# The last down projection and the closing RMSNorm in token blocks of 384, 384 and 256, the norm's scale by a product with ones, logarithm and exponential

## What was changed

The token blocks of the last stage are 384, 384 and 256 wide (before: four of 256). Eight banks instead of six get their first half ahead of the last gated values, the first two with no wait for ScalarE; for the last hidden chunk both taps of the gate half come before those of the value half, so that Silu waits for two taps and no longer three. The sum of squares over the partitions is taken and spread in one step: a matmul with a 128 x 128 matrix of ones on facc (14 of the 16 squares, added up by GpSimd with the first), and one on the square of the last chunk, into bank 6 or 7. ScalarE turns it into 1/sqrt by logarithm and exponential, in place in PSUM. VectorE does one norm operation per addition, from chunk 4 of the next block on. In the last block it norms 12 chunks; the other four are multiplied by a copy of the scale in SBUF on GpSimd, and by the gain on ScalarE.

```diff
@@ -32,9 +32,10 @@
 
 STAT_AT, CAST_AT = 3, 6
 
-TB = 4
-TBW = 256
-FSTAT_AT, FCAST_AT = 4, 8
+FBLK = ((0, 384), (384, 384), (768, 256))
+TB = 3
+FSTAT_AT = 2
+NTAIL = 4
 
 P_CW4, P_CB, P_BA, P_BX, P_LAM, P_SCW, P_MASK, P_FCW = 0, 32, 40, 48, 56, 64, 88, 92
 P_G2 = 92 + 88 * 3
@@ -170,9 +171,7 @@
             order.append((("fn", tb, m), ()))
             if tb >= 1 and m == FSTAT_AT:
                 order.append((("fst", tb - 1), ()))
-            if tb >= 1 and m == FCAST_AT:
-                order.append((("fbc", tb - 1), ()))
-    order += [(("fst", TB - 1), ()), (("fbc", TB - 1), ())]
+    order.append((("fst", TB - 1), ()))
     return order
 
 
@@ -276,8 +275,9 @@
         upr = [at("upg", [128, W], F32, o), at("upv", [128, W], F32, o + 4128)]
         acc = [at("acg", [128, W], F32, o + 2 * 4128), at("acv", [128, W], F32, o + 3 * 4128)]
         sgf = at("sgf", [128, W], F32, o + 4 * 4128)
-        fsq = [at("fsq%d" % i, [128, TBW], F32, o + i * 1024) for i in range(4)]
-        facc = [at("facc%d" % i, [128, TBW], F32, o + 4096 + i * 1024) for i in range(2)]
+        fsq = [at("fsq%d" % i, [128, 384], F32, o + i * 1536) for i in range(4)]
+        facc = [at("facc%d" % i, [128, 384], F32, o + 6144 + i * 1536) for i in range(2)]
+        rsb = at("rsb", [128, 256], F32, o + 9216)
         slab = [at("slab%d" % i, [128, SLAB // 2], BF16, R_E + i * SLAB) for i in range(NSLOT)]
         o = R_P
         par = at("par_s", [128, NPAR], F32, o); o += ((NPAR * 4 + 31) // 32) * 32
...
@@ -376,6 +377,17 @@
 
         def dn_pair(n):
             return 2 * ((3 + n) % 4)
+
+        def fin_bank(n):
+            return (6 + n) % 8 if n < 8 else (n - 8) % 6
+
+        def fin_cols(tb, k):
+            c0, w = FBLK[tb]
+            return xr[:, k, HALO + c0:HALO + c0 + w]
+
+        def up_taps(u):
+
+            return ((0, 0), (1, 0), (0, 1), (1, 1)) if u == NFC - 1 else ((0, 0), (0, 1), (1, 0), (1, 1))
 
 
         def tensor_program(pe):
@@ -651,18 +663,18 @@
                                                  start=(cl == 0), stop=(cl == FG - 1))
                         last.then_inc(result, 1)
 
-            def fin_stats(tb):
-                pe.wait_ge(facc_done, (KC - 1) * (tb + 1))
-                if tb >= 1:
-                    pe.wait_ge(frms_done, tb)
-                stats(facc[tb % 2], 6, 2)
-
-            def fin_spread(tb):
-                pe.wait_ge(fdg_done, 2 * (tb + 1))
-                if tb >= 1:
-                    pe.wait_ge(fin_done, KC * tb)
-                spread(7, 2)
-
+            def fin_sum(tb):
+
+                w = FBLK[tb][1]
+                pe.wait_ge(facc_done, (KC - 2) * (tb + 1))
+                if tb == 0:
+                    pe.wait_ge(fin_added, 8)
+                elif tb >= 2:
+                    pe.wait_ge(fin_done, KC * (tb - 1))
+                pe.matmul(ps[:, 6 + tb % 2, 0:w], lhsT=onesf[:, :], rhs=facc[tb % 2][:, 0:w], start=True, stop=False)
+                pe.wait_ge(fsq_done, KC * (tb + 1))
+                pe.matmul(ps[:, 6 + tb % 2, 0:w], lhsT=onesf[:, :], rhs=fsq[(KC * tb + KC - 1) % 4][:, 0:w],
+                          start=False, stop=True).then_inc(result, 1)
 
             for h in range(4):
                 wait_slab(("dn", 2 * NGRP - 4 + h))
@@ -672,32 +684,31 @@
 
             def fin_part(tb, m, group):
 
+                c0, w = FBLK[tb]
                 for cl in range(FG):
-                    last = pe.matmul(ps[:, (KC * tb + m) % 6, 0:TBW],
+                    last = pe.matmul(ps[:, fin_bank(KC * tb + m), 0:w],
                                      lhsT=wd[2 * group + cl // 2][:, cl % 2, m * 128:(m + 1) * 128],
-                                     rhs=gated[(NGRP - 2 + group) % 2][:, cl, tb * TBW:(tb + 1) * TBW],
+                                     rhs=gated[(NGRP - 2 + group) % 2][:, cl, c0:c0 + w],
                                      start=(group == 0 and cl == 0), stop=(group == 1 and cl == FG - 1))
                 return last
 
 
-            for m in range(6):
-                pe.wait_ge(acc_out, 8 * NGRP - (1 if m < 3 else 0))
+            for m in range(8):
+                if m >= 2:
+                    pe.wait_ge(acc_out, 8 * NGRP - (1 if m < 5 else 0))
                 fin_part(0, m, 0)
             pe.wait_ge(gated_done, FG * NGRP)
             for tb in range(TB):
                 for m in range(KC):
                     n = KC * tb + m
-                    if n >= 6:
+                    if n >= 8:
                         pe.wait_ge(fin_added, n - 5)
                         fin_part(tb, m, 0)
                     last = fin_part(tb, m, 1)
                     last.then_inc(result, 1)
                     if tb >= 1 and m == FSTAT_AT:
-                        fin_stats(tb - 1)
-                    if tb >= 1 and m == FCAST_AT:
-                        fin_spread(tb - 1)
-            fin_stats(TB - 1)
-            fin_spread(TB - 1)
+                        fin_sum(tb - 1)
+            fin_sum(TB - 1)
 
 
         def scalar_program(act):
@@ -938,17 +949,20 @@
                         pc = P_FCW + (u if wi == 0 else NFC + u) * 3
                         act.activation(out=v3(acc[wi][:, :]), in_=ps3(3 * wi), func=AF.Copy,
                                        scale=colp(pc + 2)).then_inc(acc_out, 1)
-                    act.wait_ge(utap_done, 4 * u + 3)
+                    act.wait_ge(utap_done, 4 * u + up_taps(u).index((1, 0)) + 1)
                     if u >= 1:
                         act.wait_ge(gated_done, u)
                     act.activation(out=sgf[:, HALO:W], in_=acc[0][:, HALO:W], func=AF.Silu).then_inc(silu_done, 1)
 
-            def fin_rms(tb):
+            def fin_root(tb):
+
+                w, bk = FBLK[tb][1], 6 + tb % 2
                 act.wait_ge(result, RESULT_NO[("fst", tb)])
-                if tb >= 1:
-                    act.wait_ge(frs_done, tb)
-                act.activation(out=sm[:, 80:82], in_=ps[:, 6, 0:2], func=AF.Sqrt, scale=1.0 / D,
-                               bias=sm[:, 72:73]).then_inc(frms_done, 1)
+                ln = ps[:, bk, 0:w] if tb < TB - 1 else rsb[:, :]
+                act.activation(out=ln, in_=ps[:, bk, 0:w], func=AF.Ln, scale=1.0 / D,
+                               bias=sm[:, 72:73]).then_inc(fln_done, 1)
+                act.wait_ge(fln_done, tb + 1)
+                act.activation(out=ps[:, bk, 0:w], in_=ln, func=AF.Exp, scale=-0.5).then_inc(frs_done, 1)
 
             for tb in range(TB):
                 for m in range(KC):
@@ -960,16 +974,24 @@
                     if m == 0:
                         if tb >= 2:
                             act.wait_ge(result, RESULT_NO[("fst", tb - 2)])
-                        dst = facc[tb % 2][:, :]
+                        dst = facc[tb % 2]
                     else:
-                        if n >= 4:
-                            act.wait_ge(facc_done, (KC - 1) * tb + max(m - 4, 0))
-                        dst = fsq[n % 4][:, :]
-                    act.activation(out=dst, in_=xr[:, m, HALO + tb * TBW:HALO + (tb + 1) * TBW],
-                                   func=AF.Square).then_inc(fsq_done, 1)
+                        if m >= 5:
+                            act.wait_ge(facc_done, (KC - 2) * tb + m - 4)
+                        elif tb >= 1 and m in (1, 2):
+                            act.wait_ge(facc_done, (KC - 2) * (tb - 1) + KC + m - 4)
+                        dst = fsq[n % 4]
+                    act.activation(out=dst[:, 0:FBLK[tb][1]], in_=fin_cols(tb, m), func=AF.Square).then_inc(fsq_done, 1)
                     if tb >= 1 and m == FSTAT_AT:
-                        fin_rms(tb - 1)
-            fin_rms(TB - 1)
+                        fin_root(tb - 1)
+            fin_root(TB - 1)
+            act.wait_ge(frs_done, TB)
+            act.activation(out=rsb[:, :], in_=rsb[:, :], func=AF.Exp, scale=-0.5).then_inc(rsb_done, 1)
+            for i in range(NTAIL):
+                k = KC - NTAIL + i
+                act.wait_ge(ptail_done, i + 1)
+                act.activation(out=fin_cols(TB - 1, k), in_=fin_cols(TB - 1, k), func=AF.Copy,
+                               scale=colp(P_G3 + k)).then_inc(atail_done, 1)
 
 
         def vector_program(dve):
@@ -1230,12 +1252,13 @@
 
             def up_tap(u, s, wi):
 
+                taps = up_taps(u)
                 tap, pc = 1 - s, P_FCW + (u if wi == 0 else NFC + u) * 3
                 sh = 2 - tap
                 dve.wait_ge(raw_out, 2 * u + wi + 1)
                 dve.wait_ge(acc_out, 2 * u + wi + 1)
                 if s:
-                    dve.wait_ge(utap_done, 4 * u + wi + 1)
+                    dve.wait_ge(utap_done, 4 * u + taps.index((0, wi)) + 1)
                 dve.scalar_tensor_tensor(out=acc[wi][:, HALO:W], in0=upr[wi][:, HALO - sh:W - sh],
                                          scalar=colp(pc + tap), in1=acc[wi][:, HALO:W], op0=ALU.mult,
                                          op1=ALU.add).then_inc(utap_done, 1)
@@ -1256,9 +1279,8 @@
```

(75 more changed lines are left out.)

## The program it belongs to

```python
D_MODEL, D_FF, FFN_CONV, EPS = 2048, 5632, 3, 1e-6      # x: (2, 4096, 2048) float32

def rmsnorm(x, g):
    xf = x.astype(jnp.float32)
    y = xf * lax.rsqrt(jnp.mean(xf * xf, axis=-1, keepdims=True) + EPS)
    return (y * g.astype(jnp.float32)).astype(x.dtype)

# in reference(), after the two mixers and the output projection have been added to x
    h = rmsnorm(x, g_ffn)
    u = causal_dwconv(h @ ffn_w_up, ffn_conv_w)            # (B, S, 2*D_FF), 3 taps along the sequence
    ff_gate, ff_val = u[..., :D_FF], u[..., D_FF:]
    x = x + (jax.nn.silu(ff_gate) * ff_val) @ ffn_w_down
    return rmsnorm(x, g_final)
```

## Where the time went without the edit

| | us |
|---|---|
| the runs of before that were timed | 2009.11 and 2153.56 (median 2081.34) |
| the profiled execution, device time | 2008.76 |
| its span on the slowest core | 2007.2 |
| spans of the eight cores | 2003.5 to 2007.2 |
| TensorE busy | 1888.5 (94%) |
| VectorE busy | 1082.4 (54%) |
| ScalarE busy | 766.8 (38%) |
| GpSimd busy | 111.7 (6%) |

### One profiled run, no edit

One profiled execution on the slowest core, in us unless ns is written; L12 is line 12 of the kernel. 1 busy time (PEld: TensorE's weight loads), 2 busy tenths in 40 slices (PEclk: granted clock), 3 DMA queues, 4 the chain that ended last, 5 costly groups with the idle time before them and its releaser, 6 DMA issues.

```text
span 2007.2 us, 30680 instructions; the slowest of 8 cores (2003.5 to 2007.2 us)
## 1 busy us (share of the span) xinstructions
PE 1888.5 (94%) x11748; PEld 1152.3 (57%) x11748; DVE 1082.4 (54%) x1229; ACT 766.8 (38%) x878; POOL 111.7 (6%) x192
## 2 busy tenths in 40 slices
PE   1898899898989999999999999999999999999986
PEld 1444455454546666666666656566565665655676
DVE  4867788888762111112465463555635556365447
ACT  4569788677872111011223313132131321312243
POOL 0000000000000000000000000000000000000035
PEclk9899999999999999999999999999999999999998
DMA  9945944226435544345664425434254342543404
GB/s 258 266 121 152 189 122 105 43 43 108 80 66 104 88 75 78 64 66 89 140 121 84 84 43 106 73 75 84 45 103 77 72 85 48 101 81 67 85 1 168
DMA packets 42287, 193.65 MB, mean 96 GB/s; under 512 B 4000, under 2 KB 18592, under 8 KB 22944
## 3 DMA queue, kind: packets, MB, share of 16 engines
q0 software_dynamic: 18432, 132.65, 38.4%
q1 hardware_dynamic: 23712, 59.05, 9.3%
HBM read 315.94 MB, written 8.39 MB: 162 GB/s over the span
## 4 chain that ended last, share of the span: by engine, by line
PE 73%; DVE 11%; ACT 6%; DMA 4%; issue 4%; SPq 1%; DVEq 0%; POOL 0%; ACTq 0%; POOLq 0%
PE ps L629 30%; PE ps L391 17%; PE ps L649 12%; PE ps L582 4%; PE ps L429 3%; PE ps L466 3%; DVE xc L1052 3%; PE ps L676 2%; DVE rr L1154 2%; DMA wox<-w_o 2%; DMA xm<-xmT 1%; DVE ii L1147 1%; DMA xT<-xpT 1%; DVE hT L1088 1%; DVE ab L1032 1%
## 5 line engine op out<-in xcount | busy, mean ns | idle before, releaser
L629 PE MATMUL ps<-h2T,slab 128*128 128x342 bf16 x4128 | 600.6, 307 | 0.0
L629 PEld LDWEIGHTS ps<-h2T,slab 128*128 128x128 bf16 x4128 | 399.9, 97 | 200.5 <-issue 2.9
L429 PE MATMUL ps<-hT,slab 128*128 128x342 bf16 (+1 forms) x1456 | 235.2, 318 | 19.3 <-ACT sb_c L770 7.2
L649 PE MATMUL ps<-gated,slab 128*128 128x512 bf16 x1152 | 250.1, 379 | 0.0
L391 PE MATMUL ps<-hT,slab 128*128 128x342 bf16 x1536 | 230.4, 308 | 0.0
L1272 DVE TENSOR_TENSOR xr<-ps,xr 128x1024 f32<-128x1024 f32 x144 | 172.4, 1221 | 97.3 <-PE ps L649 96.6
L1239 DVE SCALAR_TENSOR_TENSOR acv<-upv,par_s,acv 128x1024 f32<-128x1024 f32 x88 | 112.8, 1282 | 196.7 <-ACT acv L939 196.7
L429 PEld LDWEIGHTS ps<-hT,slab 128*128 128x128 bf16 x1456 | 145.5, 101 | 108.6 <-issue 25.7
L391 PEld LDWEIGHTS ps<-hT,slab 128*128 128x128 bf16 x1536 | 149.5, 97 | 75.8
L649 PEld LDWEIGHTS ps<-gated,slab 128*128 128x128 bf16 x1152 | 112.7, 98 | 134.7
L1239 DVE SCALAR_TENSOR_TENSOR acg<-upg,par_s,acg 128x1024 f32<-128x1024 f32 x88 | 112.8, 1281 | 116.8 <-ACT acg L939 116.8
(11 more groups left out here) (142 smaller groups left out, 1868.6 us busy)
## 6 DMA issues: line engine op xcount, KB each, us to landing
slab<-w_up POOLq DMA_DIRECT2D x44, 1024.0 KB, 8.8
slab<-w_inp POOLq DMA_DIRECT2D x36, 1024.0 KB, 10.4
slab<-w_dn POOLq DMA_DIRECT2D x22, 1024.0 KB, 10.7
xt<-xw SPq DMA_DIRECT2D x16, 1024.0 KB, 6.5
xm<-xmT SPq DMA_DIRECT2D x16, 514.0 KB, 15.3
xs<-xmT SPq DMA_DIRECT2D x48, 171.0 KB, 4.6
xf<-xpT SPq DMA_DIRECT2D x16, 512.0 KB, 10.5
wst<-w_lx SPq DMA_DIRECT2D x8, 1024.0 KB, 12.3
```

The lines of the kernel that those rows point to most:

```text
L429: last = pe.matmul(ps[:, bk, 0:c1 - c0], lhsT=wv[:, k, w0:w0 + 128], rhs=hT[:, k, c0:c1], start=(k == 0), stop=(k == KC - 1))
L629: last = pe.matmul(ps[:, 3 * wi + g, 0:GW], lhsT=wv[:, k, wi * 128:wi * 128 + 128], rhs=h2T[:, g, k, :], start=(k == 0), stop=(k == KC - 1))
L649: last = pe.matmul(ps[:, d0 + nb, :], lhsT=wd[cl // 2][:, cl % 2, m * 128:(m + 1) * 128], rhs=gated[H % 2][:, cl, nb * 512:(nb + 1) * 512] ...
```

## Expected

TensorE was taken to set the last stage's pace, then VectorE, then a serial tail of 15.3 us. Gains of 3.7, 0.9, 0.9 and 4.9 less 0.4 made 10 us off 2008.8: 1999 us, 8 in 10 between 1992 and 2006.

## On the chip

The kernel needs nearly the same time, 0.33% less.

| | before | after |
|---|---|---|
| device time, median of the runs | 2009.86 us (11 runs) | 2002.52 us (12 runs) |
| ratio after to before | | 0.9967, 95% interval 0.9955 to 0.9978 |
| span of the profiled execution, slowest core | 2007.2 us | 1999.7 us |
| instructions on that core | 30680 | 30198 |

The ratio is taken over the undisturbed runs alone. It means 6.6 us less, between 4.4 and 9.0. The prediction said 10 us less and a range of 1992 to 2006.

What follows compares the result with a forecast made beforehand.

Steps and rivals of the forecast that it cites:

- The start: Ahead of the last stage: TensorE's wait for gated values 3.7 us less, plus 0.9 us, half the clock's loss, back.
- The sums: Column sums and spread in TensorE's stream become two pairs of 384-wide float32 products, 1.4 us a pair: 0.4 us worse.
- VectorE's pace: Last block: addition and 384-wide norm 0.97 us per chunk against 0.88; lag 1.5 instead of 2.4 us, 0.9 better.
- The scale: Kernel's end: last square, product, logarithm, exponential about 2.1 us, hidden behind four norm operations (2.2 us); no table load.
- The tail: From the last square on: 12 instead of 16 norm operations, then the store; 10.4 against 15.3 us, 4.9 us better.
- my constant: Kernel's end, behind the last norm operation: the last store takes 3.3 us.
- the stage's pace: Last stage up to its serial end: wait 3.7, clock 0.9 and VectorE's lag 0.9 us better, column sums 0.4 worse.

## Looking back

### Why the prediction was right in time and wrong in several of its terms

The main cause of the measured 6.7 us: TensorE ends the stage 6.0 us sooner, VectorE's last addition follows it at once instead of 2 us later (1.4 us), and the part from there to the end got 0.7 us longer, because it ends with a closing DRAIN of GpSimd (the instruction in which the engine waits until its work is done) that the change brought onto the path. Of the 6.0 us, 3.5 are less idle time ahead of the stage and 1.7 the clock that no longer falls. With the four GpSimd multiplies moved back to VectorE the stage ended 3.06 us sooner still, 9.8 us ahead of the kernel before. Point by point:

**The start: right in kind, one term too small.** I had counted that TensorE waits 3.7 us less for the last gated values, and half of the 1.7 us that a clock of 0.87 over the next 13.3 us had cost. Measured: the gated values come 1.08 us sooner, TensorE's idle time ahead of them fell from 4.79 to 1.29 us, 3.5 less, and the clock didn't fall at all, which gives the whole 1.7 us. With this start undone in the changed kernel the stage took 4.06 us more: 1.08, 1.3 (two first halves of 384 less) and 1.7, and the clock was back at 0.87. TensorE had been idle 4.8 us (in two pieces, 1.1 and 3.7) ahead of the fall in the kernel before and 3.7 us in that run; with 1.3 us of idle time it stayed at 2.4 GHz.

**The sums: the price was nearly right, the balance was not.** I expected 1.4 us for each pair of 384-wide ones products, and it took 1.3, 2.6 for two. I had called the whole term 0.4 us worse. In the kernel before, the column sums and spreads in the stream took 3 x 0.34 and 0.67, 0.52 and 0.43 us, 2.6 together, and the first spread also waited 0.3 us for the diagonal matrices, so the term came out 0.3 us better. The remaining 0.5 of TensorE's 5.98 us lies in the matmuls themselves, 1.300 us for eight of 384 columns where one and a half times eight of 256 took 1.310, and in fewer restarts; this the runs don't take apart.

**VectorE's pace: the size was off.** I expected an addition and a 384-wide norm operation to take 0.97 us against TensorE's 0.88, and VectorE to lag by 1.5 us. It ended 0.53 us behind the last matmul, which is one addition. The timeline of the kernel after shows why:

```profile
1981.66 0.42 DVE L1317 TENSOR_TENSOR xr<-ps,xr 128x256 f32<-128x256 f32 x1
...
1982.00 0.60 DVE L1307 SCALAR_TENSOR_TENSOR xr<-xr,par_s,ps 128x384 f32<-128x384 f32 x1
...
1982.54 0.42 DVE L1317 TENSOR_TENSOR xr<-ps,xr 128x256 f32<-128x256 f32 x1
```

Each operation starts before the one ahead of it has ended: 0.42 + 0.60 us of durations fit into 0.88 us from addition to addition, just TensorE's pace. In the kernel before, one addition and two norm operations took 1.11 us per chunk.

**The scale: right in kind, a term too small.** From the last addition to the first norm operation of the last block it took 3.20 us, 5.46 before. I had expected 2.1 from the last square on, hidden behind four norm operations of the block ahead. From the start of the last square it was 3.05: 0.42 for the square, 1.15 for the product, 0.47 and 0.39 for logarithm and exponential, and 0.6 between them. It was not quite hidden: VectorE stood still for 0.57 us. GpSimd's last addition of squares ended only 0.06 us behind the last square and cost next to nothing. I expected no table load in the tail and there was none: the stage has one, of 1.3 us, at the first logarithm. The Trainium skill, "ScalarE: Activation LUTs", section "Table sets: the hidden batching unit", has logarithm and exponential in one set, and the trace agrees.

**The tail: this step failed.** I took the time behind the norm operations as a constant, 3.3 us for a last store, and put the end of the program on GpSimd at nothing; so I expected the tail to get 4.9 us shorter. Measured from the last addition to the end it was 15.17 us before and 15.89 after. Two things stand in the place of my constant. The stores of the last block are a stretch of their own: 2.1 MB take 7.6 us from the first issue to the last landing, however soon the last chunk is ready, so 12 norm operations instead of 16 on VectorE moved the landing by 0.04 us. And GpSimd's DRAIN at the end of the program takes 9.3 us after its last operation. At the program's start the same engine's DRAIN took 0.18 us. In the kernel before, GpSimd's last operation was an addition of squares, and the DRAIN hid behind norm operations and stores; the change gave GpSimd four multiplies in the tail, and the DRAIN ended 3.1 us after the last store had landed. One GpSimd operation added in the tail of the kernel before, for which nothing waited, cost 5.37 us.

The terms came to 10 us by 5.1 for the stage's pace and 4.9 for the tail; measured were 7.4 and -0.7. One was too small and the other failed, and the errors partly cancelled, which is luck. It says little that the time fell into the range, since the range of 14 us is wider than the whole effect.

### What to carry to other kernels

Look at what the program does after its last useful instruction, on every engine: where the chain of waits stops short of the span's end, the closing instructions fill the gap, and here GpSimd's help in the tail was paid for with its own DRAIN, which VectorE's and ScalarE's were not (they ended within 0.1 us of their engines' last operations). In a tail that ends in stores, having the last chunk ready sooner brings nothing once chunks come as fast as the DMA takes them; issuing the first store sooner or making the last block smaller should, but neither was tried here. Ask of every engine that helps along whether it keeps pace with the block width: in blocks of 256 GpSimd's additions of squares held TensorE up by 1.25 us, in blocks of 384 not at all. And fill idle time ahead of a long stretch of matmuls with work that is ready anyway: 3.5 us less of idle time (4.8 to 1.3) were worth 1.7 us on top of themselves, by the clock; with 2.8 us of idle time left it fell on some cores and not on others.

### What the runs showed of the hardware that I had not expected

- GpSimd's closing DRAIN ended 9.32 us after its last operation on all eight cores of the kernels before and after and of all variants of the latter, and 9.30 us in the kernel before with a late operation, whether that operation was an addition or a multiply. GpSimd's DRAIN at the start of the program, ahead of its first transfer, took 0.18 us. What it does in the 9.3 us, and whether they would be shorter in a program in which GpSimd issues no transfers, was not tried.
- TensorE's granted clock fell on all eight cores after 4.8 and 3.7 us of idle time and on none after 1.3 us. With blocks of 256, where it was idle for 2.8 us, it fell on two of eight. Those two ended only 0.17 us later than the others: they were 1.7 us behind in the first block, but GpSimd had caught up by then, and the wait of 1.25 us for its additions, which the other six had, was gone.
